# Two layers of a hybrid RWKV-7, attention and expert network: products of the recurrence interleaved, and work moved at the borders of stages

### What is the reference?

```python
def rms_norm(x, g, eps=RMS_EPS):
    y = xf * lax.rsqrt(jnp.mean(xf * xf, axis=-1, keepdims=True) + eps)
    return (y * g.astype(jnp.float32)).astype(x.dtype)
...
def rwkv_branch(p, h, v_first, state0, lp, vres, emit):
    r, k, v, w_lo, a_lo, g_lo = jnp.split(p, RW_SPLITS, axis=-1)
    w_pre = lp['w0'][:, None, None, :] + jnp.einsum('btl,dlc->dbtc', jnp.tanh(w_lo), lp['w_decay_up'])
    decay = jnp.exp(-jnp.exp(-jax.nn.softplus(-w_pre.astype(f32)) - 0.5))
    iclr = jax.nn.sigmoid(lp['a0'][:, None, None, :] + jnp.einsum('btl,dlc->dbtc', a_lo, lp['w_iclr_up']))
    if vres is None:
        v_first = v
    else:
        v0, v_down, v_up = vres
        v = v + (v_first - v) * jax.nn.sigmoid(v0 + (h @ v_down) @ v_up)
...
    kk = heads(k * lp['k_k']).astype(f32)
    kk = kk * lax.rsqrt(jnp.sum(kk * kk, axis=-1, keepdims=True) + 1e-12)
...
    def step(S, inp):
        r_t, w_t, k_t, v_t, kk_t, a_t = inp
        s_kk = jnp.einsum('dbhij,dbhj->dbhi', S, kk_t)
        S = S * w_t[..., None, :] - s_kk[..., None] * (kk_t * a_t)[..., None, :] + v_t[..., None] * k_t[..., None, :]
        return S, (jnp.einsum('dbhij,dbhj->dbhi', S, r_t) if emit else None)
```

### What was edited?

The products with a crossed and a straight pattern that used to stand in separate runs are issued in turn in five places of a job. The gate product moves out of the chunk walk to behind level 5, and some VectorE steps for the next job change places. The first job of each layer is prepared while the last attention units run; in layer 1 the value residual follows it, into other buffers. VectorE adds up the squares of a norm, so that one product (first norm) or three (the other norms) are left of eight. At the start the small constants and the tokens are asked for ahead of the remaining constants and parameters, and the squares come ahead of the copies of the modulation rows. The diff, cut to its core (ScalarE's helper functions only move, and `token` is `tokens` for one block):

```diff
+            sp.dma_start(rstd[:, 0:16], a["c"]).then_inc(c_loaded, 16)
+            sp.dma_start(pv[:, :], a["pv"][0]).then_inc(par_loaded, 16)
...
-            def first_norm(l):
-
-                for k in range(KT):
-                    need(act_done, "sq1", l, k)
-                    ins = mm(bank[2][:, :], C("mean"), proj[:, T * k:T * k + T], start=(k == 0), stop=(k == KT - 1))
-                pe_done.done(ins, "ms1", l)
+            def mean_square(o_, what, l, of):
+
+                need(dve_done, what + "sum", l)
+                mm(o_, C("mean"), of(0), stop=False)
+                need(act_done, what, l, KT - 2)
+                mm(o_, C("mean"), of(KT - 2), start=False, stop=False)
+                need(act_done, what, l, KT - 1)
+                return mm(o_, C("mean"), of(KT - 1), start=False)
...
+                    pe.wait_ge(const_first, 16)
+                    need(dve_done, "squares")
+                    pe_done.done(mm(bank[2][:, :], C("mean"), proj[:, 0:T]), "ms1", 0)
                     mod_turn(0, 0)
-                    first_norm(0)
...
+                first = layer_jobs(l)[0][0]
+                for u in range(len(units) + 3):
+                    if u < len(units):
+                        score(u)
+                    if u >= 3:
+                        times_values(u - 3)
+                    if u == len(units):
+                        pe.wait_ge(mw_loaded, 16 * (l + 1))
+                        if l == 0:
+                            need(dve_done, "modt", 0, 11)
+                        pe_done.done(kk_sums(first), "sums", *first)
+                    if u == len(units) + 1:
+                        need(act_done, "exp", l, len(units) - 1)
+                        pe_done.done(lora(bank[6], rows_of[0], first), "lora_w", *first)
+                    if u == len(units) + 2:
+                        need(act_done, "kkrms", *first)
+                        pe_done.done(lora(bank[7], rows_of[1], first), "lora_a", *first)
+                    if 2 <= u < len(units) + 2:
+                        turn_probs(u - 2)
+                    if l == 0:
+                        mod_step("att", u)
+
+                if l == 1:
+                    need(act_done, "exp", 1, len(units) - 1)
+                    for k in range(KT):
+                        ins = mm(bank[5][0:32, :], mvd[:, k, :], h3[:, k, :], start=(k == 0), stop=(k == KT - 1))
+                    pe_done.done(ins, "vdown")
+                    need(act_done, "vdown")
+                    need(act_done, "yatt", 1, NB - 1)
+                    for b in range(NB):
+                        if b >= 2:
+                            need(act_done, "vsig", b - 2)
+                        pe_done.done(mm(bank[2 + b % 2][:, :], mvu[0:32, P * b:P * b + P], rstd[0:32, :]), "vup", b)
...
                 need(dve_done, "ready", l)
-                pe_done.done(kk_sums(first), "sums", *first)
-                need(act_done, "kkrms", *first)
-                pe_done.done(lora(bank[6], rows_of[0], first), "lora_w", *first)
-                pe_done.done(lora(bank[7], rows_of[1], first), "lora_a", *first)
-                if emits(first):
-                    coef(first)
+                need(act_done, "sig_a", *first)
+                if l == 1:
+                    need(dve_done, "vres", 0)
                 for d in range(2):
                     gram_b(first, d, 0, 1, 2, 3)
                 first_m(first)
+                if emits(first):
+                    coef(first)
                 for jn, prev, nxt in layer_jobs(l):
                     b, q = jn[1:]
                     emit = emits(jn)
@@ -796,31 +812,54 @@
                     v_dims = pr[:, 4 + 3 * b, 256 * q:256 * q + 256].rearrange("p (c t) -> p c t", c=4)
 
                     need(pool_done, "K", *jn)
+                    if l == 1 and prev is None:
+                        need(act_done, "vsig", NB - 1)
                     if prev_emit:
                         need(act_done, "y", *prev)
                     if prev is not None:
                         need(dve_done, "n", *prev, 5, 0)
-                    pe_done.done(gram(bank[2], j_K, jn, 0), "gram_k", *jn, 0)
                     need(dve_done, "uq", *jn, 1)
-                    for s in range(8):
-                        ins = pair(bank[7][:, 64 * s:64 * s + 64], id2, j_Um[:, 0, s, :], dst=1)
-                    pe_done.done(ins, "n0", *jn)
+                    for c in range(4):
+                        for s in (2 * c, 2 * c + 1):
+                            ins = pair(bank[7][:, 64 * s:64 * s + 64], id2, j_Um[:, 0, s, :], dst=1)
+                        if c == 3:
+                            pe_done.done(ins, "n0", *jn)
+                        ins = gram(bank[2], j_K, jn, 0, (c,))
+                    pe_done.done(ins, "gram_k", *jn, 0)
 
                     for lv in range(1, 6):
                         for d in range(2):
                             need(pool_done, "um", *jn, lv, d)
                             need(dve_done, "m", *jn, lv - 1, d)
+                            if d == 1 and lv == 2:
+                                need(act_done, "tok_v", *jn)
+                            if d == 1 and lv >= 4:
+                                need(act_done, "gram_k", *jn, 1)
+                                if nxt is not None:
+                                    need(act_done, "sig_w", *nxt)
+                                if lv == 5:
+                                    need(act_done, "tok_k", *jn)
                             for c in range(4):
                                 s = 4 * d + c
                                 ins = pair(bank[3 * d][:, 64 * c:64 * c + 64], j_Um[:, lv, s, :], j_M[:, s, :], dst=1)
-                            pe_done.done(ins, "x", *jn, lv, d)
+                                if c == 3:
+                                    pe_done.done(ins, "x", *jn, lv, d)
+                                if d == 0 and lv == 1:
+                                    ins = token(bank[6], v_dims, c)
+                                    if c == 3:
+                                        pe_done.done(ins, "tok_v", *jn)
+                                if d == 1 and lv == 2 and c % 2:
+                                    gram(bank[6], j_K, jn, 1, (c // 2,))
+                                if d == 1 and lv == 4:
+                                    token(bank[6], j_K, c)
+                                if d == 1 and lv == 5:
+                                    token(bank[6], j_B, c)
 
                         if lv == 1:
                             if emit and prev is not None:
                                 if prev_emit:
                                     need(dve_done, "state", *prev, NCH - 1, 0)
                                 coef(jn)
-                            pe_done.done(tokens(bank[6][:, 0:256], v_dims, 4), "tok_v", *jn)
                             need(dve_done, "n", *jn, 0, 1)
                             ins = None
                             if prev_emit:
@@ -831,8 +870,7 @@
                                 pe_done.done(ins, "sums", *(nxt or ("end", l)))
                             pe_done.mark("ycen", *(prev or ("none", l)))
                         if lv == 2:
-                            need(act_done, "tok_v", *jn)
-                            pe_done.done(gram(bank[6], j_K, jn, 1), "gram_k", *jn, 1)
+                            pe_done.done(gram(bank[6], j_K, jn, 1, (2, 3)), "gram_k", *jn, 1)
                             if prev_emit:
                                 need(act_done, "ysq", *prev)
                                 if nxt is not None:
@@ -842,18 +880,23 @@
                             need(act_done, "gram_k", *jn, 1)
                             pe_done.done(lora(bank[6], rows_of[0], nxt), "lora_w", *nxt)
                         if lv == 4:
-                            need(act_done, "gram_k", *jn, 1)
-                            if nxt is not None:
-                                need(act_done, "sig_w", *nxt)
-                            pe_done.done(tokens(bank[6], j_K, 8), "tok_k", *jn)
+                            for s in range(4, 8):
+                                ins = token(bank[6], j_K, s)
+                            pe_done.done(ins, "tok_k", *jn)
                             if nxt is not None:
                                 need(act_done, "kkrms", *nxt)
                                 if prev_emit:
                                     need(dve_done, "yn", *prev)
                                 pe_done.done(lora(bank[7], rows_of[1], nxt), "lora_a", *nxt)
                         if lv == 5:
-                            need(act_done, "tok_k", *jn)
-                            pe_done.done(tokens(bank[6], j_B, 8), "tok_b", *jn)
+                            for s in range(4, 8):
+                                ins = token(bank[6], j_B, s)
+                            pe_done.done(ins, "tok_b", *jn)
+                            if prev_emit:
```

(148 more changed lines are left out.)

108 lines of the change are left out of this document (33 added, 75 removed), and 6 rows, old and new, of the table J.

### Where does the old version spend its time?

How to read it: one execution, slowest core, us unless ns; L and a number is a source line. 1 busy time by engine, 2 the same in 40 slices (tenths; PEclk the granted TensorE clock), 3 DMA queues, 4 the chain that set the end, 5 groups by cost and what they waited for, 6 DMA issues and landing times.

```text
span 2715.1 us, 71072 instructions
## 1 busy us (share of the span) xinstructions
PE 2503.7 (92%) x33094; PEld 1693.8 (62%) x33094; DVE 879.3 (32%) x1835; ACT 739.2 (27%) x1460; POOL 391.1 (14%) x349
## 2 busy tenths in 40 slices
PE   5998899899899999988689889699999999999998
PEld 3765788766677777766478789535445353544535
DVE  3374677622422223057556654300000001000000
ACT  3335555422322223252556533100000000000000
POOL 1320555200000003342044420000000000000000
PEclk7998999999999999999899999799999999999999
DMA  7432000033144442231000023589989999998995
GB/s 290 155 140 102 4 4 4 22 108 114 62 174 158 183 151 101 107 141 51 16 4 5 4 94 118 233 337 382 369 355 378 361 395 362 382 367 355 376 364 213
DMA packets 41544, 512.07 MB, mean 189 GB/s; under 512 B 4768, under 2 KB 6048, under 8 KB 6304
## 3 DMA queue, kind: packets, MB, share of 16 engines
q1 hardware_dynamic: 39344, 492.88, 46.4%
q10 hardware_dynamic: 1440, 12.54, 1.2%
q0 software_dynamic: 464, 2.10, 0.2%
HBM read 503.31 MB, written 4.19 MB: 187 GB/s over the span
## 4 chain that ended last, share of the span: by engine, by line
PE 86%; DVE 8%; ACT 3%; issue 1%; DMA 1%; POOL 0%; DVEq 0%; ACTq 0%
PE psum L538 85%; ACT work L1138 2%; DMA co<-in_consts 1%; PE psum L1061 1%; DVE hbuf L1595 1%; DVE rstd L1652 1%; PE psum L674 1%; DVE work L1737 1%; DVE work L1765 1%; DVE small L1670 0%; DVE proj L1645 0%; DVE work L1740 0%; DVE work L1823 0%; ACT L1138 0%; DVE work L1748 0%
## 5 line engine op out<-in xcount | busy, mean ns | idle before, releaser
L538 PE MATMUL psum<-work 64*64 64x64 f32 (+4 forms) x12596 | 481.6, 239 | 70.1 <-ACT work L1138 15.5
L538 PEld LDWEIGHTS psum<-work 64*64 64x64 f32 (+4 forms) x12596 | 413.2, 139 | 124.2 <-issue 43.9
L538 PE MATMUL psum<-ring,work 128*32 128x512 f32 (+2 forms) x5568 | 453.2, 482 | 0.0
L538 PE MATMUL psum<-moe_ring,work 128*32 128x256 f32 (+2 forms) x5952 | 432.7, 448 | 0.0
L1138 ACT ACTIVATE work<-psum 128x256 f32<-128x256 f32 (+2 forms) x548 | 216.0, 412 | 718.3 <-PE psum L538 700.1
L538 PEld LDWEIGHTS psum<-ring,work 128*32 128x32 f32 x5568 | 178.4, 110 | 255.5 <-issue 208.8
L538 PEld LDWEIGHTS psum<-moe_ring,work 128*32 128x32 f32 x5952 | 191.8, 110 | 230.0 <-issue 162.8
L538 PE MATMUL psum<-gu_h_hi,gu_w 128*128 128x512 f32 x704 | 220.6, 395 | 12.0 <-ACT gu_h_hi L1138 10.4
L538 PE MATMUL psum<-in_h,in_w 128*128 128x512 f32 (+1 forms) x960 | 213.0, 381 | 19.4 <-ACT in_h L1138 10.6
L538 PEld LDWEIGHTS psum<-in_h,in_w 128*128 128x128 f32 x960 | 170.1, 195 | 58.0 <-issue 12.2
L2020 DVE TENSOR_TENSOR work<-psum,work 128x512 f32<-128x512 f32 (+1 forms) x48 | 27.0, 617 | 463.5 <-PE psum L538 463.5
(11 more groups left out here) (202 smaller groups left out, 2946.1 us busy)
## 6 DMA issues: line engine op xcount, KB each, us to landing
ring<-in_w_exp SPq DMA_DIRECT2D x56, 2048.0 KB, 11.8
moe_ring<-in_w_exp SPq DMA_DIRECT2D x56, 1536.0 KB, 8.5
moe_ring<-in_w_exp SPq DMA_DIRECT2D x40, 2048.0 KB, 11.1
ring<-in_w_exp SPq DMA_DIRECT2D x40, 1536.0 KB, 7.9
ring<-in_w_mod SPq DMA_DIRECT2D x24, 2048.0 KB, 8.2
ring<-in_w_mrg SPq DMA_DIRECT2D x16, 1536.0 KB, 6.5
ring<-in_w_gu SPq DMA_DIRECT2D x11, 2048.0 KB, 8.0
ring<-in_w_in SPq DMA_DIRECT2D x10, 2048.0 KB, 8.3
```

Of the source, the lines that this page charges most:

```text
L538: return pe.matmul(o_, lhsT, rhs, start=start, stop=stop, **kw)
```

### What were the times without the change?

| what | value |
|---|---|
| time, median of 3 runs | 2715.94 us (2715.54 to 2717.62) |
| time of the profiled execution | 2716.94 us |
| its span | 2715.1 us |
| TensorE (PE) busy | 2503.7 us, 92% |
| VectorE (DVE) busy | 879.3 us, 32% |
| ScalarE (ACT) busy | 739.2 us, 27% |
| GpSimd (POOL) busy | 391.1 us, 14% |
| first projection begins | 56.78 us |
| recurrence of layer 0, from its first Gram product to the merge | 280.35 to 529.52 us |
| recurrence of layer 1, the same | 1355.18 to 1601.38 us |

### What was predicted before the run?

TensorE, busy for 92% of the span, was taken as the bound, with gains at its waits between stages and in faster 64x64 products. 12 + 10 + 8 + 15 + 10 = 55 us gave 2661 us, 8 times in 10 between 2638 and 2686.

### Did it help?

Change in run time: -0.65%.

The changed kernel takes 2698.36 us (median of 4 runs, 2693.08 to 2700.51) beside 2715.74 us for the kernel before (4 runs). The ratio is 0.9935, 95% interval 0.9917 to 0.9953: about 17 us faster, where 55 were forecast. The profiled execution after took 2699.55 us, its span 2697.5 us.

What follows compares the result with a forecast made beforehand.

Steps and rivals of the forecast that it cites:

- The start: Up to the first projection: small constants first and one sum end this chain about 12 us sooner; gain 12 us.
- The norms: Second norm of layer 0, first norm of layer 1 and the half-width second one: fewer products for sums of squares, 10 us.
- The border of layer 0: TensorE idle 10.01 us before `coef`: preparation inside attention and `coef` behind the Gram products gain 8 us.
- The border of layer 1: From `vdown` to the first Gram product, 31.68 us: preparation and most of the residual no longer stand ahead, gain 15 us.
- The recurrence: Sixteen jobs: newly mixed products run faster, less a wait the Gram product no longer fills; 0.6 us a job, 10 us.
- The rate of the products: Recurrence: about 180 instructions' worth a job newly mixed, at some 7 ns each, gain 1.3 us a job.
- The new wait: Recurrence: the Gram product that filled the wait for `uq` now stands behind that wait, put at 0.53 us.
- The reordered VectorE steps: Recurrence: with the Gram product behind `uq` and earlier gate, could cost 4 us a job, 64 us, giving 2725 us.

### Why was the prediction right and wrong?

The change is a bundle, and the measured outcome (0.9935, interval 0.9917 to 0.9953, some 17 us) is the difference of two large numbers: 42.1 us gained at the start, in the norms and at the borders of the recurrence, and 24.5 us lost inside the recurrence. **The main cause of the shortfall is one VectorE step, `keys` of the next job, that the change moved ahead of the state step of chunk 0.** With that step alone moved behind the decayed product of chunk 1 the kernel took 2671.58 us beside 2717.30, ratio 0.9837 (0.9820 to 0.9853): 27 us less than with it early (the difference of the two ratios, 0.0098, times 2716 us).

Measured between the VectorE steps that open the first and the last job of a layer (from here on "over fourteen jobs", both layers together), the changed kernel took 447.0 us, the one with keys later 424.0, and the kernel before 422.4. So nearly all of the loss inside the recurrence goes with this one step. Two parts of its cost can be read from the traces. The wait of TensorE for the negated U of a chunk (VectorE's step `U` in the diff) was 20.6 us over fourteen jobs and became 8.9. And in the changed kernel the granted clock fell to half four times inside such waits, of 1.61 to 1.98 us: 32.0 us ran at half the clock, 10.9 with keys later and 2.6 before, and TensorE was busy 378.4 us where it was busy 371.8 with keys later. What else a fall of the clock needs is not shown, as with only the gate product put back the waits for U were 19.7 us and 13.3 us ran at half the clock.

Another 4.3 of the 28.3 us between the two profiled executions lie ahead of the first job, where the kernels are the same, so the figure of 27 us is not all of it the step's own.

The terms of the forecast, one by one. Four of them are on the start, the norms and the borders, 45 us together, and 42.1 were measured; in part that is luck, as two came out above and two below.

- *The start, a gain of 12 us from asking for the small constants first and taking one sum of squares.* Right. The first projection began at 42.66 us and not at 56.78, 14.1 us sooner, with the tokens' squares taken from 12.31 us on and one product of 1.12 us in place of eight.
- *The norms, a gain of 10 us from three products of the sum in place of eight.* Right. From the last product ahead of the sum to the reciprocal it was 8.9 us and became 3.7 in the second norm of layer 0, 7.7 and 3.9 in the first norm of layer 1, 4.9 and 2.9 in the last: 11.0 us together.
- *The border of layer 0, a gain of 8 us from preparing the first job inside the attention.* The pause went as forecast: from the last attention output to the first product of the recurrence it is 8.1 us and was 16.2. But the preparation's own products and waits now stand in the attention, and from the first projection to that product only 2.9 us were gained (3.8 if Gram product is held against Gram product, as `coef` stood ahead of it before). That part was left out of the term.
- *The border of layer 1, a gain of 15 us from moving preparation and residual out of the way.* Right for the border (31.7 us became 15.9), with two costs left out: the way to `vdown` grew by 3.2 us, and the interval from the opening of the first job to that of the second grew from 31.6 to 35.3. Two pieces of the value residual now stand in it, 3.1 and 2.8 us of VectorE, and 12.2 us of it ran at half the clock; which of them makes the difference was not isolated.
- *The recurrence, a gain of 10 us from issuing crossed and straight products in turn, less a small new wait.* This is the step that failed: it lost 24.5. It has four parts.
  - The rate of the products came out near the forecast of 1.3 us a job: of two kernels that differ only in that, the mixed one kept TensorE busy 17.4 us less over fourteen jobs, 1.2 us a job. The closeness is in part luck. The forecast took 36 and 27.5 ns a product from rows whose length includes the end of their last product; from the start of each of these rows to the start of the next it is 0.98 us for 32 and 2.80 us for 108, which is 30.6 and 25.9 ns, and the same working gives 0.8 us a job.
  - The new wait was misread. The forecast took off 0.7 us a job because a Gram product that had filled the wait for the masks `uq` now stands behind it, and put that wait at 0.53 us. The 0.53 us are the wait for another VectorE step, the first mask, and were 3.7 us over seven jobs before and after. The wait for `uq` in the changed kernel is 0.5 us over seven jobs.
  - The forecast took busy time for time. The same two kernels differed by 1.3 us in the measured time (ratios 0.9863 and 0.9869), and by 4.0 us over those fourteen jobs; 13.4 us came back as waits, of which gaps without a releaser grew from 3.7 to 9.2 us in layer 0 and from 6.3 to 9.8 in layer 1.
  - The reordered VectorE steps stood in the forecast only as the way in which it could end slower, at 4 us a job, and not in the sum. They were worth the largest term. With `keys` early, GpSimd can run its product that needs them at once behind another, and VectorE's two decayed products of chunk 0 (0.42 us each alone) took 1.51 and 1.48 us behind these two GpSimd instructions. The U step came after them, and TensorE waited 1.61 us for it in most jobs of layer 0, some 0.65 before. Over seven jobs of layer 0 this wait grew from 4.2 to 10.8 us.
- *Other steps of the bundle.* The gate product, moved out of the chunk walk, cost about 5 us: put back behind chunk 0 alone it gave a ratio of 0.9918 (0.9901 to 0.9936). The unit key, moved from level 4 to level 1, took 1.34 us in the median instead of 0.485, as it ran beside a GpSimd instruction; put back alone it gave 0.9905 (0.9889 to 0.9922). Both intervals overlap that of the changed kernel, so neither size is shown by itself.

Putting keys, decayed products and gate back together gave 0.9857 (0.9840 to 0.9875), less than the keys alone at 0.9837. Why the older arrangement is the slower of the two was not isolated. A kernel with the job as before, but for one ScalarE step of the key, needed 431.9 us over fourteen jobs, where the kernel before needed 422.4. Half of the 9.5 us, 4.7, lies in the first job of each layer. The traces show TensorE busy 5.1 us more in it (390.8 and 385.7), with 13.2 us at half the clock and not 2.6, and waiting 5.0 us for ScalarE, which it did not before; no run takes these two apart.

The Trainium skill, "TensorE: Matmul & The Clock Gate", section "Part 3: Packing small matmuls — row/col tiling", says that products on different tiles of the array can run at once, and so overlap. A crossed and a straight pair together take all four 64x64 tiles, and one pair two, so the 17.4 us less of busy time fit it, though no run here shows the overlap itself. It is the waits around the products that decided.

### What carries over to other kernels?

Before a step is moved on an engine with time to spare (VectorE was 34% busy), look for what its earlier result releases, here a GpSimd product, and whether that can hold up the step that the critical engine waits for. A faster product stream shows up as busy time first; count it as time only after asking which wait fills the gap. Look at the granted clock inside the waits as well: four of them, of under 2 us each, went with 23.9 us at half the clock. And a bundle that gains 17 us should be cut open: one line in it was worth 27.

### What did the runs show of the hardware?

**Gaps at the loading of code.** Instructions come in packets, most of them of 16 KB, on queue q8, one about every 3.5 us in the recurrence for all engines together. The changed kernel's DMA view from 340 to 344 us (forty slices of 0.1 us), and then TensorE's timeline:

```profile
GB/s 0 0 0 0 0 0 0 0 0 0 0 0 0 0 0 164 0 0 0 0 0 0 0 0 0 0 0 0 0 0 0 0 0 0 0 0 0 0 0 0
...
q8 instruction: 1, 0.02, 1.5%
```

```profile
341.82 0.69 PE L542 MATMUL psum<-work 64*64 64x64 f32 x31
343.90 1.30 PE L542 MATMUL psum<-work 64*64 64x64 f32 x32 [1.39 <-issue]
```

The packet begins at 341.5 us, TensorE stops at 342.5 and goes on at 343.90, 2.4 us behind the packet's begin. So it is with all 28 gaps of 0.25 us or more without a releaser in the seven jobs of layer 0 in four traces (3 in the kernel before, 9 in the changed one, 11 with `keys`, decayed products, gate and unit key put back, and 5 with the products in separate runs as well): each ends 2.2 to 2.9 us after a packet began. With packets 3.5 us apart some one in five would do so by chance. That the stream runs dry of instructions is argued from this; no run changed the code's size. It fits that with the products in turn there are 11 of these gaps, and 5 without; but the kernel with only `keys` moved has 4, with its products in turn as well.

**The clock at the border of layer 0.** The changed kernel reaches the first product of the recurrence sooner, but runs at half the clock for longer behind it. Before, and then after (columns: us, then busy us and instructions of each engine, clock, DMA share and GB/s; a clock of 0.50 is 1.2 GHz, and 1.00 is 2.4):

```profile
280.00:283.00 3.00, 2.65 (x22) 2.27 (x24) 0.00 (x0) 0.00 (x0) 0.29 (x1) 0.50 0.00 0
283.00:285.00 2.00, 1.40 (x18) 1.17 (x15) 1.57 (x4) 0.00 (x0) 0.68 (x1) 0.81 0.00 0
285.00:287.00 2.00, 1.98 (x66) 2.00 (x68) 1.16 (x2) 0.00 (x0) 1.50 (x4) 1.00 0.00 0
```

```profile
263.40:266.00 2.60, 2.60 (x25) 2.58 (x27) 2.13 (x4) 0.34 (x2) 2.60 (x3) 0.50 0.02 6
266.00:269.00 3.00, 2.39 (x35) 2.02 (x34) 1.44 (x3) 0.00 (x0) 2.20 (x5) 0.50 0.00 0
269.00:272.00 3.00, 3.00 (x75) 2.90 (x73) 0.81 (x2) 0.00 (x0) 1.04 (x2) 0.50 0.00 0
272.00:275.00 3.00, 2.97 (x135) 2.63 (x134) 2.02 (x7) 1.91 (x5) 2.09 (x3) 0.94 0.02 5
```

Before, the clock is back at full at 283.8 us, 3.4 us behind the first product, and after at 272.3 us, 9.0 us behind it. The half clock lasted 30.7 us in both: it began at 253.1 us before and at 241.6 after, each time while TensorE waited 2.82 us for ScalarE in the attention. So its end moved with its begin, by 11.4 us, and that of the first product by 17.0. The interval from the opening of the first job to that of the second in layer 0 is 31.3 us in the changed kernel and was 28.8.

**The clock inside the recurrence.** In the changed kernel the clock fell to half inside waits of TensorE of 1.61, 1.97, 1.98 and 1.98 us, and stayed there until 425.9, 1368.0, 1429.5 and 1552.3 us, 23.9 us in all. With the keys moved back it fell once, at 1342.8 us, behind a wait of 0.89 us that ended at 1342.4, for 3.4 us.
